# Down projection of a gated MLP: plain fp32 matmuls on two column halves of TensorE in place of split fp32r weights and inputs

### What does this kernel compute?

```python
h = rms_norm(x, norm_ffn_g[l]) * (1.0 + sc2) + sh2
up = causal_dwconv(h @ w_up[l], ffn_conv_w[l], ffn_conv_b[l])     # w_up (2048, 2 * 5632)
u_act, u_lin = jnp.split(up, 2, axis=-1)
x = x + gt2 * ((jax.nn.silu(u_act) * u_lin) @ w_down[l])          # w_down (5632, 2048)
return rms_norm(x, final_g)
```

### What was edited?

The `dn` units are no longer split. TensorE reads them from `raw` as plain fp32, and `uf` as plain fp32 too. `uf` becomes double-buffered; `u_parts`, its two operations and the semaphores `u_hi_made` and `u_lo_made` go. The k-tiles of a unit alternate between two column halves: k-tiles 0 and 2 have the first 64 columns of the array (stationary operand of 64 columns, output in partitions 0 to 63 of the bank), 1 and 3 the last 64 (partitions 64 to 127). `both` adds the two halves at the end as before. Each instruction is built with an array tile of 128 rows x 64 columns at column 0 or 64; all other matmuls have the tile of 128 x 128. The high slots rotate over the split units alone.

```diff
-        if key[0] not in ("ada", "g"):
+        if key[0] not in ("ada", "g", "dn"):
             order = LATE_HI_ORDER if late else EARLY_HI
...
-        uf, t2 = at("uf", [P, QT, OWN], F32, t2)
-
-        u_parts, t2 = at("u_parts", [P, 2, QT, 2 * OWN], F32R, t2)
+        uf, t2 = at("uf", [P, 2, QT, OWN], F32, t2)
...
+        def down_weights(key, t):
+
+            return raw[:, raw_at[key][0], t * MC:(t + 1) * MC]
...
             def down(g, n):
                 key = ("dn", g, n)
-                weights_ready(key)
-                pe.wait_ge(u_lo_made, g + 1)
+                pe.wait_ge(*loaded(key))
+                pe.wait_ge(uf_made, g + 1)
...
                 for t in range(QT):
                     if t and t % (QT // len(halves(key))) == 0:
-                        weights_ready(key, 1)
-
-                    w_h, w_l = parts(key, t, MC, 0, MC)
-                    pe.matmul(ps[:, DOWN_BANK + n], u_parts[:, g % 2, t], w_h, start=g == 0 and t == 0, stop=False)
-                    mm = pe.matmul(ps[:, DOWN_BANK + n], u_parts[:, g % 2, t], w_l, start=False,
-                                   stop=g == GROUPS - 1 and t == QT - 1)
+                        pe.wait_ge(*loaded(key, 1))
+
+                    half = slice(t % 2 * OWN, (t % 2 + 1) * OWN)
+                    mm = pe.matmul(ps[half, DOWN_BANK + n], uf[:, g % 2, t], down_weights(key, t),
+                                   start=g == 0 and t < 2, stop=g == GROUPS - 1 and t >= QT - 2)
                 mm.then_inc(unit_done, 1)
...
-            def high(key, j=0):
+            def high(key):
+                if key[0] == "dn":
+                    return
...
             def weight_low(key):
+                if key[0] == "dn":
+                    return
...
                     v.wait_ge(silu_made, g + 1)
-                    if g:
-                        v.wait_ge(u_lo_made, g)
-                    v.tensor_tensor(uf[:], silu[:], conv_l[:], ALU.mult).then_inc(uf_made, 1)
+                    if g >= 2:
+                        v.wait_ge(unit_done, chunk_end(("dn", g - 2)))
+                    v.tensor_tensor(uf[:, g % 2], silu[:], conv_l[:], ALU.mult).then_inc(uf_made, 1)
```

More of the change, by code:

```diff
@@ L241, in build @@
     w_at = {key: w for w, key in enumerate(w_keys)}
+    split_at = {key: n for n, key in enumerate(key for key in w_keys if key[0] != "dn")}
     CH = chunks()
@@ L470, in build @@
         conv_a_made, silu_made, uf_made = sem("conv_a_made"), sem("silu_made"), sem("uf_made")
-        u_hi_made, u_lo_made = sem("u_hi_made"), sem("u_lo_made")
         x3_made, out_gained, sq3_made, sum3 = sem("x3_made"), sem("out_gained"), sem("sq3_made"), sem("sum3")
@@ L567, in _, with weights_ready @@
         def _(pe):
-            def weights_ready(key, j=0):
-                pe.wait_ge(lo_made, w_at[key] + 1 + j)
+            def weights_ready(key):
+                pe.wait_ge(lo_made, split_at[key] + 1)
             def parts(key, k, width, m0, m1):
@@ L801, in _ @@
         def _(act):
-            def high(key, j=0):
+            def high(key):
+                if key[0] == "dn":
+                    return
                 full, hi, _ = split_of(key)
-                part = halves(key)[j]
-                act.wait_ge(*loaded(key, j))
+                act.wait_ge(*loaded(key))
                 if hi_at[key][1]:
                     act.wait_ge(*used(hi_at[key][1]))
-                act.activation(hi[:, part], full[:, part], ACT.Copy).then_inc(hi_made, 1)
+                act.activation(hi, full, ACT.Copy).then_inc(hi_made, 1)
             def h_half(q):
@@ L951, in later @@
                     act.activation(silu[:], conv_a[:], ACT.Silu).then_inc(silu_made, 1)
[L952 to L956, removed]
             def second_norm_root():
@@ L1062, in _ @@
             rows_out(("end", 1))
-            high(w_keys[-1], 1)
             rows_out(("end", 2))
@@ L1091, in weight_low @@
             def weight_low(key):
+                if key[0] == "dn":
+                    return
                 full, hi, lo = split_of(key)
-                for j, part in enumerate(halves(key)):
-                    v.wait_ge(hi_made, w_at[key] + 1 + j)
-                    v.tensor_tensor(lo[:, part], full[:, part], hi[:, part].bitcast(F32), ALU.subtract).then_inc(lo_made, 1)
+                v.wait_ge(hi_made, split_at[key] + 1)
+                v.tensor_tensor(lo, full, hi.bitcast(F32), ALU.subtract).then_inc(lo_made, 1)
             def mac_row(i, q, r):
@@ L1289, in later @@
                     v.tensor_tensor(ya_lo[:, ts], gelu[:, ts], ya_hi[:, ts].bitcast(F32), ALU.subtract).then_inc(ya_lo_made, 1)
[L1290 to L1293, removed]
             def pool_out():
```

### Where does the old version spend its time?

How to read it: one execution, slowest core, us unless ns; L and a number is a source line. 1 busy time by engine, 2 the same in 40 slices (tenths; PEclk the granted TensorE clock), 3 DMA queues, 4 the chain that set the end, 5 groups by cost and what they waited for, 6 DMA issues and landing times.

```text
span 1214.6 us, 11180 instructions; the slowest of 8 cores (1187.0 to 1214.6 us)
## 1 busy us (share of the span) xinstructions
PE 1039.4 (86%) x4288; PEld 716.7 (59%) x4288; DVE 990.0 (82%) x873; ACT 671.1 (55%) x585; POOL 33.4 (3%) x37
## 2 busy tenths in 40 slices
PE   4677587999999678798878889969999999999996
PEld 1567466888888444465444445636665655555555
DVE  3776369899899878778878887769988889898887
ACT  2130054565565585654555546657666676666665
POOL 0000000000000006200000000000000000000001
PEclk9655678988888889978998789978888988888988
DMA  9996756777777899999999999979999999999993
GB/s 288 342 344 215 229 182 230 259 259 260 260 260 260 264 327 322 339 340 336 342 342 338 340 340 338 342 274 336 340 340 338 341 338 332 340 342 338 342 338 130
DMA packets 55167, 369.38 MB, mean 304 GB/s; under 512 B 7851, under 2 KB 9803, under 8 KB 11083
## 3 DMA queue, kind: packets, MB, share of 16 engines
q1 hardware_dynamic: 55115, 368.67, 89.6%
HBM read 368.12 MB, written 0.52 MB: 304 GB/s over the span
## 4 chain that ended last, share of the span: by engine, by line
PE 48%; DMA 25%; DVE 16%; ACT 5%; issue 3%; SPq 2%; POOL 1%; DVEq 0%; ACTq 0%
DVE w_lo L1095 9%; PE ps L577 8%; PE ps L579 8%; PE ps L578 8%; DMA raw<-ada_w 7%; PE ps L583 6%; PE ps L584 6%; PE ps L585 6%; DMA raw<-w_pa 5%; DMA raw<-w_dn 4%; ACT w_hi L808 4%; DMA xT<-x_t 2%; DMA raw<-w_gb 2%; DMA raw<-w_pb 2%; DVE acc L1109 2%
## 5 line engine op out<-in xcount | busy, mean ns | idle before, releaser
L1095 DVE TENSOR_TENSOR w_lo<-raw,w_hi 128x2048 fp32r<-128x2048 f32 (+1 forms) x254 | 566.9, 2250 | 98.2 <-ACT w_hi L808 95.6
L808 ACT ACTIVATE w_hi<-raw 128x2048 fp32r<-128x2048 f32 (+1 forms) x254 | 472.2, 1876 | 211.0 <-DMA raw<-w_pa 39.8
L578 PE MATMUL ps<-w_hi,h_hi 128*66 128x512 f32 (+1 forms) x704 | 300.3, 427 | 0.0
L579 PE MATMUL ps<-w_lo,h_hi 128*66 128x512 f32 (+1 forms) x704 | 299.9, 426 | 0.0
L1109 DVE SCALAR_TENSOR_TENSOR acc<-raw,cact,acc 128x1024 f32<-128x1024 f32 x164 | 210.9, 1286 | 77.4 <-DMA raw<-ada_w 73.9
L577 PE MATMUL ps<-w_hi,h_hi 128*66 128x512 f32 x480 | 208.2, 434 | 47.4 <-DVE w_lo L1095 41.3
L579 PEld LDWEIGHTS ps<-w_lo,h_hi 128*66 128x66 f32 (+1 forms) x704 | 106.9, 152 | 75.6 <-issue 11.7
L578 PEld LDWEIGHTS ps<-w_hi,h_hi 128*66 128x66 f32 (+1 forms) x704 | 107.7, 153 | 67.3 <-issue 9.5
L577 PEld LDWEIGHTS ps<-w_hi,h_hi 128*66 128x66 f32 x480 | 72.8, 152 | 105.0 <-DVE w_lo L1095 50.8
L577 PE MATMUL ps<-w_hi,h_lo 128*66 128x512 f32 (+1 forms) x224 | 97.2, 434 | 29.6 <-DVE w_lo L1095 29.2
L583 PE MATMUL ps<-h_hi,w_lo 128*128 128x512 f32 x256 | 109.2, 427 | 11.6 <-DVE w_lo L1095 7.9
(11 more groups left out here) (154 smaller groups left out, 889.7 us busy)
## 6 DMA issues: line engine op xcount, KB each, us to landing
raw<-ada_w SPq DMA_DIRECT2D x96, 1024.0 KB, 17.0
raw<-w_ua SPq DMA_DIRECT2D x44, 1024.0 KB, 14.4
raw<-w_ul SPq DMA_DIRECT2D x44, 1024.0 KB, 15.3
raw<-w_dn SPq DMA_DIRECT2D x43, 1024.0 KB, 16.4
raw<-w_x SPq DMA_DIRECT2D x16, 1024.0 KB, 11.4
raw<-w_gr SPq DMA_DIRECT2D x16, 1024.0 KB, 18.3
raw<-w_gb SPq DMA_DIRECT2D x16, 1024.0 KB, 19.7
raw<-w_ga SPq DMA_DIRECT2D x16, 1024.0 KB, 19.5
```

The costliest lines, as they stand in the source:

```text
L578: pe.matmul(out, a_hi, b_hi, start=False, stop=False)
L579: return pe.matmul(out, a_hi, b_lo, start=False, stop=stop)
L808: act.activation(hi[:, part], full[:, part], ACT.Copy).then_inc(hi_made, 1)
L1095: v.tensor_tensor(lo[:, part], full[:, part], hi[:, part].bitcast(F32), ALU.subtract).then_inc(lo_made, 1)
```

### What were the times without the change?

| what | value |
|---|---|
| three timed runs | 1203.62, 1205.32, 1205.63 us |
| profiled execution | 1216.39 us |
| span of its slowest core (7), first to last instruction | 1214.6 us |
| spans of the 8 cores | 1187.0 to 1214.6 us |
| TensorE, weight loads, VectorE, ScalarE busy (core 7) | 86%, 59%, 82%, 55% |
| HBM read | 368.12 MB, 304 GB/s over the span |
| VectorE `w_lo` (L1095) | 254 operations, 566.9 us |
| ScalarE `w_hi` (L808) | 254 operations, 472.2 us |

### What was expected?

Weight transfers were taken to bound the MLP at 37.1 us a group. Steady part 0 and end -4.3 us gave 1205.3 - 4.3 = 1201.0 us; range 1198.5 to 1204 for this case, 1196 to 1256 overall.

### What happened to the run time?

Run time stayed within half a per cent, down by 0.38%.

| | before | after |
|---|---|---|
| median, 21 runs each | 1205.34 us | 1200.04 us |
| ratio, with 95% interval | | 0.9962 (0.9946 to 0.9978) |
| profiled execution, slowest core | 1214.6 us (core 7) | 1196.8 us (core 7) |
| VectorE busy | 990.0 us | 890.7 us |
| ScalarE busy | 671.1 us | 587.6 us |

A forecast was written before the change was run, and what follows sets the result against it.

The forecast's parts named there:

- The bound: In the MLP the weights' transfers set the pace, 37.1 us a group; the removed ScalarE and VectorE work saves nothing there.
- The unit of 1.96 us: On TensorE a plain `dn` unit takes 1.96 us with both column halves streaming at once, against 2.01 before.
- The +0.49 us for each run: Each run of `dn` units, two a group, starts and ends with a pair alone, adding 0.49 us on TensorE.
- Changes of the tiling at 0 in the sum: Switching between full array and halves costs 0 to 0.3 us, four times a group; counted as zero.
- The end: Behind the last transfers, `dn 9` and `dn 10` lose their `w_lo` waits: 3.0 to 5.3 us less, 4.3 taken.
- Rival A: The column halves don't overlap: 3.93 us a `dn` unit, TensorE becomes the bound, +31 to +53 us, put at 1250; chance 0.34.
- the slack of 2.6 us a group: TensorE's idle time at group borders, 22.8 us over 8.9 groups: what it can be slowed by before becoming the bound.
- the lower price: Cost of halves not overlapping if the clock were full: `dn` unit 3.42 us, +31 us, 1236 us.
- Rival B: Halves overlap in part, the other half's load stays open: 2.56 us a `dn` unit, +3 to +8, about 1210 us; chance 0.14.
- The rule on row groups: From the Trainium skill: a load overlaps a running matmul only where row groups differ; here both halves use all rows.
- Rival C: Freed ScalarE and VectorE speed the steady part: at best 2.6 us a group, 29 us, 1176 us; chance 0.02.

The follow-up runs named there:

- experiment 2: The kernel before with the change made in down groups 0 to 8 alone: ratio 0.9993 against the kernel before, 1198.25 against 1199.12 us.
- experiment 3: The kernel after, with ScalarE and VectorE still splitting `dn` units of groups 0 to 8 into a slot TensorE doesn't read: 0.9955 against the kernel before.
- experiment 1: The kernel before with the change made in down groups 9 and 10 alone: ratio 0.9945 against the kernel before, 1194.17 against 1199.12 us.
- experiment 4: The kernel after with every k-tile but one of group 0 on the lower column half: ratio 1.0146 against the kernel before, runs of 1210.71 and 1222.39 us.
- experiment 5: The kernel after with k-tiles 0 and 1 on the lower half, 2 and 3 on the upper: 0.9925 against the kernel before, 1191.73 against 1199.12 us.

### Why was the prediction right, and where its steps missed?

**The bound: right.** DMA share 1.00 at 340 GB/s before and after, with 183 us of busy time gone (99 on VectorE, 84 on ScalarE) and the nine groups up to `dn 9` at 325.2 and 325.0 us; experiments 2 and 3 show it from both sides.

**The unit of 1.96 us: right.** It was 8 x 0.427 / 2 = 1.71 us at the full clock, stretched to a mean clock of 0.87. Measured at the full clock it is 1.72, since the halves stream together: 3.43 against 1.72 us, a factor of 2.0. The prediction set beside it that three column tiles reach 79% of the ideal (the Trainium skill, TensorE: Matmul & The Clock Gate, Part 3). By that, a unit would take an estimated 2.2 us at the full clock; the measurement decides. The mean clock was read as 0.81 for 68% of the time and 1.00 for the rest; the trace has 57%, 38%, and 0.50 for 5%, behind the waits. That moves the old unit of 2.01 us by 0.02 only.

**The +0.49 us for each run: wrong.** I had the second low pair run beside the next k-tile's first, so that a pair at each border is alone. Both halves start within 0.1 us. It was 0.98 us in the 8.8 of a group, hidden under the slack, and 1.7 to 2.0 us in the estimates for the end.

**Changes of the tiling at 0 in the sum: within the bound of 0.3 us.** The last `ul` matmul starts at 1167.32 and takes 0.23; the first L713 starts at 1167.63, 0.08 us later. Eight pairs in four steps end at 1169.35 and L732 starts at 1169.50: 0.15 us. If the array drains at a change, as the Trainium skill has it (TensorEngine Tiling (Array Packing), Key Properties), this is all that it costs at these two borders.

**The end: the place and the cause right, the size with some luck.** `dn 9` and `dn 10` take from 1167.63 to 1185.98, 18.4 us, against 22.8 in the earlier trace rows; 17.5 to 19.8 was the estimate. Experiments 1 and 2 put the gain there. But the stretch ran at the full clock throughout, for which the sum gave 17.5, and in that sum three terms were off. The 1.7 us of lone pairs don't exist; TensorE waits 1.1 us for the last transfers (0.59 and 0.52), which was put at nothing; and with the borders the three turns cost 3.5 us, not 2.1 (1180.18 to 1181.21 is 1.03 for one). Together that is -1.7 + 1.1 + 1.4 = +0.8 us. Where the 4.4 us come from can be estimated from the rows: waits of 1.1 us in place of 3.9 are 2.8. The seven matmuls behind the wait of 2.93 us, from 1191.24 to 1194.33, took 3.1 us at a clock of mostly 0.50, 1.5 more than at the full one. And 8 units of 1.72 in place of 8 x 0.228 are 0.8. The turns give some 0.7 back.

**Rival A: the mechanism is real, the price was wrong by a factor of two to three.** Measured +17 us (by its interval +8 to +27), worked out +31 to +53. The term that failed is the slack of 2.6 us a group. It was read as idle time at a mean clock of 0.87, while the trace of experiment 4 had 1.00; I moved only the `dn` units to the full clock in the lower price, and not the 96 matmuls beside them, which give back 96 x (0.251 - 0.228) = 2.2 us a group. Then hardly anything is left for the steady part, and the end pays nearly alone. This holds for the one chip on which it ran; where the clock stands at 0.81 for half of the time, as in the kernel before, the price may be another.

**Rival B: out.** Two pairs take a step of 0.43 us at the full clock, where B at the mean clock wanted 0.64. Loads pass under running matmuls, four of them within 0.20 us, although all use the same 128 rows. The rule on row groups that I had weighed (the Trainium skill, TensorE: Matmul & The Clock Gate, What overlaps and what doesn't) doesn't hold for column halves here.

**Rival C: out**, by the DMA share and by experiments 2 and 3.

### What carries over to other kernels?

Where transfers set the pace, taking over a quarter of VectorE's work away was worth nothing until the last chunks; look at the stretch from the last landing to the end, since what stands there between a weight's landing and its matmul is paid in full. Plain fp32 with 64 stationary columns costs no more TensorE time here than the split with 128 (1.72 against 8 x 0.228 = 1.82 us a unit at the full clock), if the k-tiles of a unit are shared out over the two column halves, in either order. When idle time is used as slack, redo the whole group at the clock that the engine would then have, not only the part that grows. A mean clock hides its levels, and a level of 0.50 behind a long wait is itself a price of waiting.

### What did the runs show of the hardware that was not expected?

- Two column halves of 64 are twice as fast as one: 3.43 against 1.72 us for four plain fp32 matmuls of 512 columns (8 pairs) at the full clock.
- The halves run ahead of each other: with two k-tiles in a row on the same half, the other half's first matmul still starts at once (experiment 5), and a unit takes no longer.
- In experiment 4 TensorE never paused between 850 and 1150 us, and all eight cores were granted 1.00 throughout. The other kernels profiled on that chip had means of 0.91 to 0.98 per core between 900 and 1100 us. The difference gives no sign that an idle half raises the clock: over 850 to 1150 us the levels of the others are 1.00 too and, for 5 to 15% of the time, 0.50 at long waits such as the 4.76 us above.
- One kernel doesn't have one clock. Between 850 and 1150 us the kernel after never stood at 0.81 in one profiled execution. In another, on the third chip, cores 0 to 3 stood there for 98% of the time and more, cores 4 to 7 for 36 to 41%.
